# Fifteen threshold-search steps are moved from the projections of the sliding branch into its attention, and the memory branch gets a second bank for its value products

## The chip, the cores and the metric

The kernel runs on one core of a Trainium2 chip. The metric is the device time of one execution in microseconds (us), lower is better. A profiled execution also gives a trace, with the start and the length of every instruction on TensorE (PE, and PEld for its weight loads), VectorE (DVE), ScalarE (ACT), GpSimd (POOL) and of the DMA queue that SyncE (SP) feeds.

## What is computed

One layer of a streaming encoder on 2048 tokens of width 1024, in float32. Cut to what matters here:

```python
proj = rmsnorm(x, g_in) @ w_in        # split into the columns of three branches
y_a = sliding window attention with sinks (8 heads of 64, 2 key heads, chunks of 64)
y_b = sparse attention: for every query the 256 keys with the highest index score
y_c = attention over 256 memory tokens (4 heads of 128)
u   = einsum('bsnc,ncd->bsnd', stack([y * silu(z) for each branch]), w_branch)
out = rmsnorm(x + (sum over branches of sigmoid(gate) * u) @ w_out, g_final)
```

The 256 best keys of a query are found by a search for a threshold: 32 steps, one for each bit of a 32-bit number. A step sets a trial bit, counts for every query how many scores pass it, and keeps or drops the bit. Steps depend on each other: a step starts with the counts of the one before.

## The kernel before

The tokens are worked through in four groups (g = 0 to 3) of 512 tokens, each of four tiles of 128. One function, `order_of_work`, writes the order of all steps of a group as one list, and every engine walks through this list with its own instructions. An engine executes strictly in this order; semaphores join the engines.

**A projection unit** is one output block of 128 columns: 24 matmuls into one accumulation bank ("L887" in the trace), float32 split into a high and a low part, three products per block of rows. ACT and DVE then empty the bank. The eight accumulation banks are: five shared by projections (`pj`) and scores (`s`), rotating, by default three for `pj` (0, 1, 2) and two for `s` (3, 4); one, PV, for the value products of attention; two, TR, for transposes.

**In a group the order is:** the units of the index and the index scores; one search step; the four query units of the memory branch (`cq`), a search step behind each; attention of the memory branch (branch "c", 4 items, one per head); two units of `z_a`, a search step behind each; the list of `turned` units of the sliding branch (`ak`, `av`, four `q`, then two more `z_a`), with a search step behind each of the first five; attention of the sliding branch (branch "a", 8 items); units of the sparse branch and its attention ("b"). All 32 steps must be done when "b" begins. 11 of them lie ahead of the turned units, 5 beside these, 16 in attention "a" (`PER_A = 2` for each of 8 items).

**A search step** is, on DVE, `settled` (L1517 and L1521: keep or drop the bit of the step before, for which it waits for that step's counts) and the new trial threshold (L1529), then two counts (L1510, tiles 0 and 1); on ACT two sign passes with a summed output (L1052, tiles 2 and 3), each over as many scores as the tile has admissible keys (384 and 512 in group 0, 896 and 1024 in group 1, 1408 and 1536 in group 2).

**A turned unit** with rotary goes through a chain: DVE multiplies the bank with sines (L1473) and cosines (L1476), ACT takes the high part fH (L1072), POOL the low part fL (L1218), PE swaps halves (L918, L919), DVE adds (L1363), ACT (L1142) and DVE (L1635) write the result ("halve"). PE issues the swap of a unit behind the matmuls of the next unit.

**An attention item** in "a" or "c": PE makes scores into a bank (L806 to L809 in "a", L813 to L815 in "c"); DVE takes the maxima (`maxima`, L1397 to L1405); ACT takes exponentials (`exps`, L1023 and L1027); PE transposes the result in two halves j = 0, 1 (L786); ACT copies the high part (`turned_hi`, ptH, L1041), DVE the low part (`turned_lo`, ptL, L1428); PE multiplies with the values into PV (`products`, L854), one half behind the transposes; DVE takes the result out (`gated`, L1450 in "c", L1459 in "a"). Gate and output units of other branches are woven between on PE, and their banks are emptied behind on ACT (L1086) and DVE (L1485). For every item i and half j the engines' own order is:

- ACT: ptH(i, j); with j = 1 the exponentials of item i + 1; the sign passes of this half's steps; then the emptying of woven units.
- DVE: ptL(i, j); with j = 0 `gated` of item i - 1 and the maxima of item i + 1; the counts of this half's steps; then woven units.

An item's steps are shared out by `half_of(parts, j)`, which is `parts[j * len(parts) // 2:(j + 1) * len(parts) // 2]`: of two steps one falls to each half, of three one to the first and two to the second.

In "c", all scores wait until the last query unit has been emptied by DVE, and the first products of an item wait until `gated` of the item before has emptied PV.

Of the kernel before, what the change touches and what calls it, by code (L numbers as in the profile page):

```python
# [12 lines left out]
P = 128  # L13
# [64 lines left out]
def order_of_work():  # L78
# [70 lines left out]
    def turned(specs, beside=(), counting=None, selecting=None, tables=False, finishing=None):  # L149

        units = []
        for n_unit in range(len(specs) + 1):
            if n_unit < len(specs):
                role, src, col, more = specs[n_unit]
                units.append(unit(role, src, col, **more))
            elif beside:
                role, src, col, more = beside[0]
                unit(role, src, col, **more)
            if n_unit:
                st = units[n_unit - 1]  # L160
                if st.role in ("av", "mv", "kv", "kiw"):
                    steps.append(Step("turn", unit=st, tr=take("tr")))
                    f_freed.append(("tr_full", n["tr"]))
                if st.role in ROPED:
                    swaps.append(take("tr"))
# [32 lines left out]
    def finish(g, first=0, last=2 * NT):  # L198

        for half in range(first, last):  # L200
            steps.append(Step("finish", g=g, tr=take("tr"), i=half, evac=last_out.evac))
# [8 lines left out]
    def norm(source, g, first=0, last=KC):  # L210

        for k in range(first, last):
            steps.append(Step("norm", source=source, g=g, i=n["normed"], k=k, tr=take("tr")))
# [17 lines left out]
    def attention(branch, g, units, front, end, used=None):  # L231
# [10 lines left out]
        for tt, h in items:  # L242
            it = Step("item", tt=tt, h=h, pv=take("pv"), chunks=[], exps=[])
            it.i = len(group.items)
# [23 lines left out]
            it.tr, it.p = take("tr", it.groups), take("p", it.groups)  # L268
            group.items.append(it)
            it.parts = counted(g, {"a": PER_A, "c": PER_C}[branch]) if branch != "b" else None  # L270
            if (branch, h) == ("b", 3) or (branch, tt) == ("a", 1) or branch == "c":
                it.scale = take("tr")
# [41 lines left out]
    steps.append(Step("inverse", tr=take("tr")))  # L314
# [9 lines left out]
    for g in range(NG):  # L324
# [34 lines left out]
        for role, src, col, more in z_a[:2]:  # L359
# [3 lines left out]
               + [("q", "w_in", A_Q + i * P, dict(g=g, i=i)) for i in range(4)], beside=z_a[2:], counting=g)  # L363
# [31 lines left out]
        for m in range(KC):  # L395
# [7 lines left out]
            elif g + 1 == NG and m >= KC // 2:  # L403
                first = 2 * (m - KC // 2)
                steps.append(Step("finish", g=g, tr=take("tr"), i=first, evac=half_out.evac))
    finish_last(NG - 1)
    return steps, every, pj_bank, s_bank, s_freed, x_freed, f_freed, swaps


def hybrid_block(nc, x, mem, positions, g_in, w_in, attn_sinks, g_mem, w_mem_kv, w_branch, w_out,  # L410
                 g_final, out):
    steps, units, pj_bank, s_bank, s_freed, x_freed, f_freed, swaps = order_of_work()
# [15 lines left out]
    with ctx:  # L428
# [193 lines left out]
        bank = [ctx.enter_context(nc.psum_tensor(f"bank{i}", [P, T], F32)) for i in range(5)]  # L622
        PJ, SC = [bank[i] for i, _ in pj_bank], [bank[i] for i, _ in s_bank]
        PV = ctx.enter_context(nc.psum_tensor("PV", [P, T], F32))
        TR = [ctx.enter_context(nc.psum_tensor(f"TR{i}", [P, T], F32)) for i in range(2)]
# [12 lines left out]
        freed_by = {n: S[n] for n in ("act_pj", "dve_pj", "act_s", "dve_s", "p_exp", "pool_x", "tr_full")}  # L638
# [139 lines left out]
        def _(pe):  # L778
            def transposes(tr, blocks, first=0):

                if tr >= 2:
                    pe.wait_ge(S["tr_free"], tr - 1)
                for at_col, src in blocks:
                    k, m = src.shape[0], int(np.prod(src.shape[1:]))
                    bank = TR[tr % 2][0:m, at_col:at_col + k]
# [3 lines left out]
            def scores(it, branch, g, chunks=None):  # L789
                if branch != "c":  # L790
                    pe.wait_ge(S["stack_lo"], it.k)
                for e, c, size, s in it.chunks if chunks is None else [it.chunks[n] for n in chunks]:
                    wait_bank(s_bank, s)
# [37 lines left out]
            def products(it, branch, j):  # L831

                if j == 0 and it.pv:
                    pe.wait_ge(S["dve_pv"], it.pv)
# [3 lines left out]
                bank = PV  # L838
# [26 lines left out]
            def projected(st, first, last):  # L865
# [6 lines left out]
                for n in range(first, last):  # L872
                    half, k, i = n // 12, n % 12 // 3, n % 3
                    row = k if up else half * BC + k
                    if n % 12 == 0:
# [4 lines left out]
                        if up or half == 0:  # L880
                            wait_bank(pj_bank, st.u + half)
# [15 lines left out]
            for st in steps:  # L897
# [15 lines left out]
                elif st.kind == "rope":  # L913
                    lanes = rows_of(st.unit)
                    pe.wait_ge(S["tr_free"], st.tr - 1)
                    pe.wait_ge(S["f_lo"], st.k + 1)
                    bank = TR[st.tr % 2][lanes, :]
# [5 lines left out]
                elif st.kind == "index":  # L923
# [4 lines left out]
                    for n, (tt, h, c, size, banks, _) in enumerate(st.parts):  # L928
                        for first, part, s in banks:
                            wait_bank(s_bank, s)  # L930
# [43 lines left out]
        def _(act):  # L974
# [57 lines left out]
            def turned_hi(it, branch, j):  # L1032
# [8 lines left out]
                nc.scalar.activation(ptH[place][:, cols], TR[tr % 2][:, cols], ACT.Copy).then_inc(S["pt_hi"], 1)  # L1041
# [60 lines left out]
            for st in steps:  # L1102
# [23 lines left out]
                elif st.kind == "norm":  # L1126
# [3 lines left out]
                    nc.scalar.activation(hH[:, k, 0:nt * P], TR[st.tr % 2][:, 0:nt * P], ACT.Copy,  # L1130
# [157 lines left out]
        def _(dve):  # L1288
# [56 lines left out]
            def turned_values(un, tr):  # L1345

                dve.wait_ge(S["tr_full"], tr + 1)
                cols = TR[tr % 2][:, 0:NT * P].rearrange("p (t c) -> p t c", t=NT)
# [9 lines left out]
            def rotated(st):  # L1358
# [4 lines left out]
                TT(turn[lanes, st.k % 4, :], TR[st.tr % 2][lanes, :], turn[lanes, st.k % 4, :], ALU.add).then_inc(S["tr_free"], 1)  # L1363

            def window_values(un, tr):

                dve.wait_ge(S["tr_full"], tr + 1)
                if un.role == "av":
                    src = TR[tr % 2][:, :].rearrange("p (n a c) -> p n a c", a=2, c=HD)
                    parts = [(src[:, 0:2], wv_early[:, 1:3]), (src[:, 2:4], wv_late[:, :])]  # L1370
                    parts = [(values, to[:, :, :, 0:HD], to[:, :, :, HD:P]) for values, to in parts]
                else:
                    hi, lo = (m[:, :, un.h * P:(un.h + 1) * P] for m in (mVH, mVL))
                    parts = [(TR[tr % 2][:, 0:MEM].rearrange("p (n c) -> p n c", c=P), hi, lo)]
# [47 lines left out]
            def turned_lo(it, branch, j):  # L1422
# [5 lines left out]
                TT(ptL[place][:, cols], TR[tr % 2][:, cols], ptH[place][:, cols].bitcast(F32), ALU.subtract).then_inc(S["tr_free"], 1)  # L1428

            def scaled(it, branch):  # L1430
# [4 lines left out]
                bank = TR[it.scale % 2][:, :]  # L1435
# [6 lines left out]
            def gated(it, branch):  # L1442
# [4 lines left out]
                bank = PV  # L1447
# [151 lines left out]
            for st in steps:  # L1599
# [6 lines left out]
                elif st.kind == "norm":  # L1606
                    k, nt = st.k, 2 if st.source == "mem" else NT
                    dve.wait_ge(S["h_hi"], st.i * KC + k + 1)
                    STT(hL[:, k, 0:nt * P], TR[st.tr % 2][:, 0:nt * P],  # L1609
# [4 lines left out]
                elif st.kind == "inverse":  # L1614
                    dve.wait_ge(S["tr_full"], st.tr + 1)
                    nc.vector.tensor_copy(freqs[:, :], TR[st.tr % 2][:, 0:1]).then_inc(S["tr_free"], 1)
# [101 lines left out]
                elif st.kind == "finish":  # L1718
# [5 lines left out]
                    TT(row, TR[st.tr % 2][:, :], row, ALU.add).then_inc(S["tr_free"], 1)  # L1724
# [30 lines left out]
```

## Time and profile before

| | |
|---|---|
| three runs | 2771.76, 2772.98, 2774.68 us (median 2772.98) |
| the profiled execution | 2779.62 us, of which the span from first to last instruction is 2777.7 us |
| busy share of the span | PE 91%, DVE 64%, ACT 49%, POOL 15% |
| mean granted TensorE clock | 0.974 of full speed |
| chain that ended last | PE 51%, DVE 21%, ACT 15%, no releaser seen ("issue") 10% |

The busy shares are means over stages with different limits, so that a stage is read by its own rows: the windows view gives for a stretch its length, the busy time of PE, PEld, DVE, ACT and POOL with the number of instructions, the granted TensorE clock (1.00 is full), the DMA share and GB/s; the timeline gives start, length and order of the instructions, with the idle time ahead of one and who ended it in brackets; the waits view gives who waited for whom: us in total, times, longest.

### The profile page before, as it was taken

Reading aid. Unit: us, or ns where it says so; the run is one execution under the profiler, and the core shown is the slowest. Engines: PE = TensorE matmul, PEld = TensorE weight load, DVE = VectorE, ACT = ScalarE, POOL = GpSimd, SP = SyncE. Lnnn points to the kernel's source line nnn. Section 1 sums busy time; section 2 is a strip of 40 time slices with the busy share of each in tenths; the row PEclk is TensorE's granted clock in tenths of the full one; section 3 lists DMA queues with packets and bytes.
Section 4 is the critical chain, followed back from the end, with each engine's and each line's share of the span. In section 5 each row is a group of like instructions: output and inputs, shape, how many; then the busy total and the mean of one; then the engine's idle time right before and its main releaser. Section 6 shows DMA issues by size and latency. Waiting matters only on the chain.

```text
span 2777.7 us, 37283 instructions
## 1 busy us (share of the span) xinstructions
PE 2523.1 (91%) x13093; PEld 2097.9 (76%) x13093; DVE 1787.0 (64%) x3597; ACT 1372.4 (49%) x2769; POOL 411.3 (15%) x397
## 2 busy tenths in 40 slices
PE   5998999998999999998899999999988878888997
PEld 5776888776778888887677778888666667777886
DVE  6567676224767777227778788732688888766642
ACT  5455644343646444225656545522576673444441
POOL 5424353440000000100000000010000000000000
PEclk8999999999999999999999999999999999999999
DMA  5656585785353521564243421156424324111125
GB/s 177 217 181 213 167 281 151 254 276 174 134 169 121 169 84 62 197 223 156 99 156 110 149 94 47 46 177 224 168 90 129 107 92 159 61 54 54 56 84 187
DMA packets 172585, 399.36 MB, mean 144 GB/s; under 512 B 13808, under 2 KB 96752, under 8 KB 162416
## 3 DMA queue, kind: packets, MB, share of 16 engines
q1 hardware_dynamic: 172400, 396.96, 43.3%
q8 instruction: 107, 1.75, 0.2%
q14 instruction: 78, 0.64, 0.1%
HBM read 308.31 MB, written 88.60 MB: 143 GB/s over the span
## 4 chain that ended last, share of the span: by engine, by line
PE 51%; DVE 21%; ACT 15%; issue 10%; DMA 1%; POOL 1%; DVEq 0%; SPq 0%; ACTq 0%; POOLq 0%
PE bank L887 37%; PE PV L854 5%; PE TR L786 5%; ACT signs L1052 4%; ACT prob L1027 3%; ACT prob L1017 3%; DVE ptL L1428 2%; ACT ptH L1041 2%; DVE score L1649 2%; DVE nmx L1397 2%; DVE prob L1387 2%; PE bank L797 2%; PE bank L798 1%; DVE zs L1459 1%; DVE flags L1575 1%
## 5 line engine op out<-in xcount | busy, mean ns | idle before, releaser
L887 PE MATMUL bank<-hH,pairs 128*128 128x512 f32 (+1 forms) x3584 | 1156.4, 393 | 17.3 <-DVE zs L1491 7.6
L887 PEld LDWEIGHTS bank<-hH,pairs 128*128 128x128 f32 x3584 | 677.8, 191 | 155.5 <-issue 18.2
L887 PE MATMUL bank<-hL,pairs 128*128 128x512 f32 (+2 forms) x1792 | 702.6, 392 | 0.0
L1052 ACT ACTIVATE signs<-score,bits 128x384 int8<-128x384 f32 (+7 forms) x256 | 335.8, 1312 | 214.3 <-DVE bits L1529 201.3
L1428 DVE TENSOR_TENSOR ptL<-TR,ptH 128x512 fp32r<-128x512 f32 (+1 forms) x384 | 257.1, 671 | 274.1 <-ACT ptH L1041 270.8
L887 PEld LDWEIGHTS bank<-hL,pairs 128*128 128x128 f32 (+1 forms) x1792 | 342.3, 191 | 64.5
L1041 ACT ACTIVATE ptH<-TR 128x512 fp32r<-128x512 f32 (+1 forms) x384 | 220.0, 577 | 342.2 <-PE TR L786 341.1
L1510 DVE TENSOR_SCALAR_CACHE_REDUCE above<-score,bits 128x256 uint8<-128x256 f32 (+10 forms) x280 | 348.2, 1244 | 9.5
L786 PE MATMUL TR<-identR,prob 128*128 128x128 f32 x1480 | 231.6, 278 | 77.8 <-ACT prob L1027 49.4
L786 PEld LDWEIGHTS TR<-identR,prob 128*128 128x128 f32 x1480 | 179.2, 141 | 149.7 <-ACT prob L1027 63.1
L887 PE MATMUL bank<-ysH,pairs 128*128 128x512 f32 x768 | 256.7, 397 | 9.2 <-issue 5.2
L1208 POOL TENSOR_TENSOR pairs<-raw,pairs 128x512 fp32r<-128x512 f32 x164 | 218.8, 1343 | 311.5 <-ACT pairs L986 311.1
L854 PE MATMUL PV<-ptH,vS 128*64 128x256 f32 x1096 | 228.9, 301 | 19.9 <-DVE zs L1459 19.6
L1017 ACT ACTIVATE prob<-prob,lows 128x512 f32<-128x512 f32 (+8 forms) x256 | 189.6, 744 | 44.8 <-DVE lows L1387 44.5
L887 PE MATMUL bank<-mergedH,pairs 128*128 128x512 f32 x512 | 168.0, 399 | 9.2 <-DVE hL L1609 4.8
L887 PEld LDWEIGHTS bank<-ysH,pairs 128*128 128x128 f32 x768 | 146.3, 191 | 38.3 <-issue 6.1
L986 ACT ACTIVATE pairs<-raw 128x512 fp32r<-128x512 f32 x164 | 100.8, 621 | 122.0 <-DMA raw<-in_w_in 58.3
L854 PEld LDWEIGHTS PV<-ptH,vS 128*64 128x64 f32 x1096 | 135.3, 136 | 26.1 <-DVE zs L1459 25.7
L854 PE MATMUL PV<-ptL,vS 128*64 128x256 f32 x548 | 153.1, 279 | 0.0
L887 PE MATMUL bank<-ysL,pairs 128*128 128x512 f32 x384 | 152.2, 396 | 0.0
L1225 POOL TENSOR_TENSOR merged<-merged,sg 128x512 f32<-128x512 f32 x56 | 76.5, 1369 | 467.0 <-DVE sg L1485 467.0
L1218 POOL TENSOR_TENSOR fL<-fT,fH 128x512 fp32r<-128x512 f32 (+1 forms) x52 | 66.5, 1279 | 500.3 <-ACT fH L1072 500.3
(210 smaller groups left out, 3636.1 us busy)
## 6 DMA issues: line engine op xcount, KB each, us to landing
pairs<-w_split SPq DMA_DIRECT2D x444, 512.0 KB, 3.5
w_split<-pairs SPq DMA_DIRECT2D x74, 1024.0 KB, 5.0
raw<-in_w_in SPq DMA_DIRECT2D x106, 256.0 KB, 5.6
xs<-in_x SPq DMA_DIRECT2D x4, 2048.0 KB, 9.0
rows<-in_x SPq DMA_DIRECT2D x16, 512.0 KB, 4.9
table<-trig SPq DMA_DIRECT2D x48, 128.0 KB, 3.2
raw<-in_w_branch SPq DMA_DIRECT2D x24, 256.0 KB, 5.6
out<-rows SPq DMA_DIRECT2D x3, 2048.0 KB, 7.5
```

The lines of the kernel that those rows point to most:

```text
L786: last = nc.tensor.transpose(bank, src, identR[first:first + k, first:first + k].bitcast(F32))
L854: last = nc.tensor.matmul(bank[0:v.shape[1], col], v, pr[:, p], start=(j == 0 and b == 0 and i == 0), stop=(last_block and i == 2), skip_g ...
L887: done = nc.tensor.matmul(PJ[st.u + half * up][0:min(st.width, P), 0:st.n_tok], lhs, rhs[:, row, 0:st.n_tok], start=(n % 12 == 0 and (up o ...
L986: nc.scalar.activation(hi_of(un)[:, half], blocks_of(raw[wt % 2][:, :, :], un)[:, half], ACT.Copy).then_inc(S["hi_ready"], 1)
L1017: nc.scalar.activation(part, part, ACT.Exp, bias=low, scale=-1.0, accum_out=sums[:, i, col:col + 1]).then_inc(S["p_exp"], 1)
L1027: last = nc.scalar.activation(held(it)[:, first + o:first + o + 256], SC[s][:, o:o + 256], ACT.Exp, bias=nmx[:, it.m % 2, i:i + 1], scale= ...
L1041: nc.scalar.activation(ptH[place][:, cols], TR[tr % 2][:, cols], ACT.Copy).then_inc(S["pt_hi"], 1)
L1052: nc.scalar.activation(signs[:, 0:keys], score[:, tt, 0:keys], ACT.Sign, bias=thr.bitcast(F32)[:, tt:tt + 1], scale=-1.0, accum_out=cnt[:, ...
L1208: nc.gpsimd.tensor_tensor(lo_of(un)[:, half], blocks_of(raw[wt % 2][:, :, :], un)[:, half], hi_of(un)[:, half].bitcast(F32), ALU.subtract) ...
L1225: nc.gpsimd.tensor_tensor(sum_m, sum_m, gate_of(st.gates[half]), ALU.add).then_inc(S["pool_x"], 1)
L1428: TT(ptL[place][:, cols], TR[tr % 2][:, cols], ptH[place][:, cols].bitcast(F32), ALU.subtract).then_inc(S["tr_free"], 1)
L1510: link(TS(above[:, 0:keys], score[:, tt, 0:keys], of.bitcast(F32)[:, tt:tt + 1], 0.0, compare, ALU.add, accum_out=cnt[:, tt:tt + 1]))
```

## The change

Three edits in the plan, and what they need in the instructions:

1. In groups 0 to 2 no search step stands beside the turned units of the sliding branch any more. Attention "a" takes three steps per item in these groups, in place of two, until 32 are done: 11 + 7 x 3 = 32, so items 0 to 6 have three steps and item 7 none. Group 3 stays as it was.
2. In "c", the scores of head h wait for query unit h alone.
3. In "c", the value products take turns between PV (bank 5) and bank 2, and projection units have banks 0 and 1 alone meanwhile. Behind "c" the projections rotate over 0, 1, 2 again, and a unit that gets bank 2 waits for the `gated` that emptied it.

The transpose banks are now handed out by the same bookkeeping (`take_turned`); the rule by which they alternate and what they wait for is the same.

```diff
+    def take_turned(k=1):
+        for _ in range(k):
+            take_bank("tr", ("tr_free", take("tr") + 1))
+        return n["tr"] - k
...
-    last_use, kinds, turn_of = [None] * 5, dict(pj=(0, 1, 2), s=(3, 4)), dict(pj=0, s=0)
-    pj_bank, s_bank = [], []
-
-    def three_for_scores(yes):
+    last_use, turn_of = [None] * 8, dict(pj=0, s=0, pv=0, tr=0)
+    kinds = dict(pj=(0, 1, 2), s=(3, 4), pv=(5,), tr=(6, 7))
+    banks_of = dict(pj=[], s=[], pv=[], tr=[])
+
+    def three_for_scores(yes, values=False):
         kinds["pj"], kinds["s"] = ((0, 1), (2, 3, 4)) if yes else ((0, 1, 2), (3, 4))
+        kinds["pv"] = (5,)
+        if values:
+            kinds["pj"], kinds["pv"] = (0, 1), (5, 2)

     def take_bank(kind, freed):
         bank = kinds[kind][turn_of[kind] % len(kinds[kind])]
         turn_of[kind] += 1
-        (pj_bank if kind == "pj" else s_bank).append((bank, last_use[bank]))
+        banks_of[kind].append((bank, last_use[bank]))
         last_use[bank] = freed
...
             it = Step("item", tt=tt, h=h, pv=take("pv"), chunks=[], exps=[])
+            take_bank("pv", ("dve_pv", n["pv"]))
...
-            it.parts = counted(g, {"a": PER_A, "c": PER_C}[branch]) if branch != "b" else None
+            it.parts = counted(g, PER_C if branch == "c" else PER_A if g == NG - 1 else PER_A + 1) if branch != "b" else None
...
+        queries = []
         for i in range(4):
-            queries = unit("cq", "w_in", C_Q + i * P, i=i)
+            queries.append(unit("cq", "w_in", C_Q + i * P, i=i).used)
             select_bits(g, PER_UNIT)
-        attention("c", g, branch_units(2, g, 0, 2), 12, 0, queries.used)
+        three_for_scores(False, values=True)
+        attention("c", g, branch_units(2, g, 0, 2), 12, 0, queries)
+        three_for_scores(False)
...
         turned([("ak", "w_in", A_K, dict(g=g)), ("av", "w_in", A_V, dict(g=g))]
-               + [("q", "w_in", A_Q + i * P, dict(g=g, i=i)) for i in range(4)], beside=z_a[2:], counting=g)
+               + [("q", "w_in", A_Q + i * P, dict(g=g, i=i)) for i in range(4)], beside=z_a[2:],
+               counting=g if g == NG - 1 else None)
...
             def scores(it, branch, g, chunks=None):
                 if branch != "c":
                     pe.wait_ge(S["stack_lo"], it.k)
+                else:
+                    pe.wait_ge(S["dve_pj"], it.x.used[it.h])
...
             def products(it, branch, j):
-                if j == 0 and it.pv:
-                    pe.wait_ge(S["dve_pv"], it.pv)
+                if j == 0:
+                    wait_bank(banks_of["pv"], it.pv)
...
                     if st.branch == "c":
-                        pe.wait_ge(S["dve_pj"], st.used)
                         if st.g:
                             pe.wait_ge(S["mem_in"], 16 * st.g)
```

## Rows read from the trace of the kernel before

**Rows 1.** Windows: first `z_a` unit to first scores of "a", groups 0, 1, 2.

```profile
186.90:259.60 72.70, 62.10 (x255) 48.85 (x253) 49.52 (x92) 34.38 (x71) 31.43 (x24) 0.95 0.70 224
762.80:826.30 63.50, 58.16 (x255) 46.89 (x253) 42.92 (x94) 31.25 (x55) 6.38 (x5) 1.00 0.53 174
1387.00:1456.00 69.00, 62.22 (x254) 50.11 (x253) 51.44 (x94) 39.08 (x56) 6.37 (x5) 0.93 0.48 159
```

**Rows 2.** Waits of PE in these stretches, groups 0 and 2.

```profile
PE TR L918 <- POOL fL L1218: 9.9, 5, 3.3
...
PE TR L918 <- POOL fL L1218: 6.8, 3, 2.9
```

**Rows 3.** The chain, group 0: two turned units of the sparse branch.

```profile
388.55 5.44 PE bank L887 x24
...
394.45 5.44 PE bank L887 x24
```

**Rows 4.** Windows: attention "a", groups 0 and 2.

```profile
259.00:357.70 98.70, 96.21 (x551) 82.42 (x550) 65.88 (x198) 64.10 (x185) 33.46 (x32) 1.00 0.61 192
...
1456.00:1567.20 111.20, 100.92 (x551) 86.98 (x550) 91.86 (x193) 75.11 (x157) 3.01 (x8) 0.95 0.34 112
```

**Rows 5.** Timeline, ACT: exponentials of items 2 and 7, groups 0, 1, 2.

```profile
285.57 0.19 ACT L1023 ACTIVATE esnk<-snk 128x4 f32<-128x4 f32 x1
...
344.69 0.20 ACT L1023 ACTIVATE esnk<-snk 128x4 f32<-128x4 f32 x1
...
852.90 0.19 ACT L1023 ACTIVATE esnk<-snk 128x4 f32<-128x4 f32 x1
...
913.03 0.20 ACT L1023 ACTIVATE esnk<-snk 128x4 f32<-128x4 f32 x1
...
1484.95 0.19 ACT L1023 ACTIVATE esnk<-snk 128x4 f32<-128x4 f32 x1
...
1553.62 0.20 ACT L1023 ACTIVATE esnk<-snk 128x4 f32<-128x4 f32 x1
```

**Rows 6.** Timeline, "a" in group 2: ACT and DVE around one step.

```profile
1503.64 0.58 ACT L1041 ACTIVATE ptH<-TR 128x512 fp32r<-128x512 f32 x1
...
1504.32 0.69 DVE L1428 TENSOR_TENSOR ptL<-TR,ptH 128x512 fp32r<-128x512 f32 x1 [1.42 <-ACT ptH L1041]
...
1507.80 0.15 DVE L1517 TENSOR_TENSOR bits<-small 128x4 int32<-128x4 f32 x1
...
1508.39 1.47 ACT L1052 ACTIVATE signs<-score,bits 128x1408 int8<-128x1408 f32 x1 [4.17 <-DVE bits L1529]
...
1511.47 0.19 ACT L1052 ACTIVATION_READ_ACCUMULATOR signs<-score,bits 128x1 f32 x1
1511.56 0.58 ACT L1086 ACTIVATE sg<-bank 128x512 f32<-128x512 f32 x1
```

**Rows 7.** Timeline, ACT in "a": one step's signs, groups 1 and 0.

```profile
873.76 1.04 ACT L1052 ACTIVATE signs<-score,bits 128x896 int8<-128x896 f32 x1 [4.17 <-DVE bits L1529]
...
876.08 0.58 ACT L1086 ACTIVATE sg<-bank 128x512 f32<-128x512 f32 x1
...
329.99 0.62 ACT L1052 ACTIVATE signs<-score,bits 128x384 int8<-128x384 f32 x1 [4.10 <-DVE bits L1529]
...
331.46 0.58 ACT L1086 ACTIVATE sg<-bank 128x512 f32<-128x512 f32 x1
```

**Rows 8.** Timeline, DVE in group 0 while POOL splits weights.

```profile
198.51 1.21 DVE L1521 SCALAR_TENSOR_TENSOR bits<-bits 128x4 int32<-128x4 int32 x1
```

**Rows 9.** Groups by line: PE in "c", all four groups.

```profile
L813 PE MATMUL bank<-memkv,qst 128*128 128x256 f32 x64 | 19.7, 308 | 7.3 <-DVE qst L1495 7.3
...
L854 PE MATMUL PV<-ptH,memkv 128*128 128x512 f32 x64 | 23.8, 454 | 9.0 <-DVE zs L1450 9.0
```

**Rows 10.** Timeline, DVE in "c" of group 2.

```profile
1350.60 1.42 DVE L1397 TENSOR_REDUCE nmx<-bank 128x2 f32<-128x512 f32 x2
...
1388.90 0.69 DVE L1450 TENSOR_TENSOR zs<-PV,zs 128x512 f32<-128x512 f32 x1
```

More of the change, by code:

```diff
@@ L161, in turned @@
                 if st.role in ("av", "mv", "kv", "kiw"):
-                    steps.append(Step("turn", unit=st, tr=take("tr")))
+                    steps.append(Step("turn", unit=st, tr=take_turned()))
                     f_freed.append(("tr_full", n["tr"]))
                 if st.role in ROPED:
-                    swaps.append(take("tr"))
+                    swaps.append(take_turned())
                     steps.append(Step("rope", unit=st, k=st.k, tr=swaps[-1], first=(st is units[0])))
@@ L200, in finish @@
         for half in range(first, last):
-            steps.append(Step("finish", g=g, tr=take("tr"), i=half, evac=last_out.evac))
+            steps.append(Step("finish", g=g, tr=take_turned(), i=half, evac=last_out.evac))
     def finish_last(g):
@@ L212, in norm @@
         for k in range(first, last):
-            steps.append(Step("norm", source=source, g=g, i=n["normed"], k=k, tr=take("tr")))
+            steps.append(Step("norm", source=source, g=g, i=n["normed"], k=k, tr=take_turned()))
         if last == KC:
@@ L313, in order_of_work @@
     norm("mem", 0)
-    steps.append(Step("inverse", tr=take("tr")))
+    steps.append(Step("inverse", tr=take_turned()))
     prepare("x", 0)
@@ L404, in order_of_work @@
                 first = 2 * (m - KC // 2)
-                steps.append(Step("finish", g=g, tr=take("tr"), i=first, evac=half_out.evac))
+                steps.append(Step("finish", g=g, tr=take_turned(), i=first, evac=half_out.evac))
     finish_last(NG - 1)
-    return steps, every, pj_bank, s_bank, s_freed, x_freed, f_freed, swaps
+    return steps, every, banks_of, s_freed, x_freed, f_freed, swaps
 def hybrid_block(nc, x, mem, positions, g_in, w_in, attn_sinks, g_mem, w_mem_kv, w_branch, w_out,
                  g_final, out):
-    steps, units, pj_bank, s_bank, s_freed, x_freed, f_freed, swaps = order_of_work()
+    steps, units, banks_of, s_freed, x_freed, f_freed, swaps = order_of_work()
     x_v = x[0].rearrange("(g t p) d -> g p t d", t=NT, p=P)
@@ L620, in hybrid_block @@
         mVL = memkv[:, 3072:4096].rearrange("p (t n) -> p t n", t=2)
[L622 to L625, printed above, removed]
+        bank = [ctx.enter_context(nc.psum_tensor(name, [P, T], F32))
+                for name in ("bank0", "bank1", "bank2", "bank3", "bank4", "PV", "TR0", "TR1")]
+        PJ, SC, PV, TR = ([bank[i] for i, _ in banks_of[kind]] for kind in ("pj", "s", "pv", "tr"))
         names = """mem_rows_in x_in rows_in half_done small_in gfin_in raw_in0 raw_in1 pair_out0 pair_out1
@@ L637, in hybrid_block @@
         block = ctx.enter_context(nc.Block())
-        freed_by = {n: S[n] for n in ("act_pj", "dve_pj", "act_s", "dve_s", "p_exp", "pool_x", "tr_full")}
+        freed_by = {n: S[n] for n in ("act_pj", "dve_pj", "act_s", "dve_s", "p_exp", "pool_x", "dve_pv", "tr_full", "tr_free")}
         def blocks_of(tile, un):
@@ L880, in projected @@
                         if up or half == 0:
-                            wait_bank(pj_bank, st.u + half)
+                            wait_bank(banks_of["pj"], st.u + half)
                     if st.moving == "m" and st.m == 0 and i == 0:
@@ L1040, in turned_hi @@
                 cols = slice(0, width(it, j, branch))
-                nc.scalar.activation(ptH[place][:, cols], TR[tr % 2][:, cols], ACT.Copy).then_inc(S["pt_hi"], 1)
+                nc.scalar.activation(ptH[place][:, cols], TR[tr][:, cols], ACT.Copy).then_inc(S["pt_hi"], 1)
             def signs_of(g, bits_done):
@@ L1427, in turned_lo @@
                 place, cols = place_of(it, j)[0], slice(0, width(it, j, branch))
-                TT(ptL[place][:, cols], TR[tr % 2][:, cols], ptH[place][:, cols].bitcast(F32), ALU.subtract).then_inc(S["tr_free"], 1)
+                TT(ptL[place][:, cols], TR[tr][:, cols], ptH[place][:, cols].bitcast(F32), ALU.subtract).then_inc(S["tr_free"], 1)
             def scaled(it, branch):
@@ L1434, in scaled @@
                     dve.wait_ge(S["dve_pv"], it.pv - 1)
-                bank = TR[it.scale % 2][:, :]
+                bank = TR[it.scale][:, :]
                 if branch == "b":
@@ L1446, in gated @@
                     dve.wait_ge(S["tr_free"], it.scale + 1)
-                bank = PV
+                bank = PV[it.pv]
                 if branch == "c":
@@ L1723, in _ @@
                     row = rows[:, tt, half * T:(half + 1) * T]
-                    TT(row, TR[st.tr % 2][:, :], row, ALU.add).then_inc(S["tr_free"], 1)
+                    TT(row, TR[st.tr][:, :], row, ALU.add).then_inc(S["tr_free"], 1)
                 elif st.kind == "row_scale":
```

33 lines of the change are left out of this document (16 added, 17 removed).

## The prediction

> **What bounds the kernel now.** I read by stage. First the windows of the two stretches between which search steps are moved. From the first `z_a` unit to the first scores of "a" 72.7, 63.5 and 69.0 us pass in groups 0, 1 and 2 [rows 1], and the waits view puts 9.9 us of PE's idle time in group 0 and 6.8 us in group 2 on POOL's fL, the end of the rotary chain [rows 2]. DVE is late there: it takes the next unit's sines only after counts and `halve`. What PE could do shows in the turned units of the sparse branch, which have no search step beside them: starts 5.90 us apart, 5.44 us of it the 24 matmuls [rows 3]. So this stretch has slack to win.
>
> Then attention "a". PE is busy for 96.2 of 98.7 us in group 0, and for 100.9 of 111.2 in group 2 [rows 4], which looks like a PE bound. The spacing of the items says otherwise. Between the exponentials of items 2 and 7, five items, pass 59.1, 60.1 and 68.7 us in groups 0, 1 and 2 [rows 5]: 11.82, 12.03 and 13.73 us an item. PE's work per item is the same in all groups; what grows is the sign passes. One step's two passes hold ACT for 1508.39 to 1511.56, 3.17 us, in group 2 [rows 6], 2.32 us in group 1 and 1.47 us in group 0 [rows 7]. From group 1 to 2 that is 0.85 us a step, 1.70 for the two steps of an item, and the item grows by 1.70. So both steps lie on the ring that sets the item's length: ptH, ptL, `gated` and maxima on DVE, settle, signs A, ptH, exponentials, signs B, next ptH. ACT's only idle time in it, 4.17 us ahead of signs A [rows 6], is waiting for DVE. By the same rule group 0's item would be 1.70 us shorter than group 1's and is 0.21 us shorter; ACT also splits incoming weights there, in the same queue, to which I put the other 1.5 us, so that its ring is as full. I take all three groups as bound by this ring, PE in second place.
>
> **The change, part by part.**
>
> *A third step in "a".* It goes into half 1, behind signs B, where ACT has nothing else to do before the next ptH. It can't overlap with B, since it needs B's counts. Its length on the ring: until ACT's accumulator read has ended, 0.10 us past the start of the next instruction (1511.47 + 0.19 against 1511.56); the signal to DVE, 0.10 us as from ptH to ptL (1503.64 + 0.58 to 1504.32); settle and trial, 1507.80 to 1508.39, 0.59 us; and its own signs [rows 6]. So 0.79 us and the signs: 3.96, 3.11 and 2.26 us in groups 2, 1 and 0. DVE's counts run beside the signs and are shorter.
>
> How often: the exponentials of item 7 stand behind the third steps of items 0 to 5, so they come 6 x 3.96 = 23.8, 18.7 and 13.6 us later. At the end, item 6's third step delays ptH of item 7 once more, but item 7 has no steps, so its second half comes sooner; until its last products I count +2.6, +1.3 and +0.4 us: in group 2 the first products of item 7 start 3.05 us late behind their ptL, and those of its second half no longer wait for theirs (0.41 us won). In all 26.4, 20.0 and 14.0 us, together +60.4. Bounds: with settle and signals hidden, signs alone, 6 x (3.17 + 2.32 + 1.47) = +42. Above, in group 0, settle can meet POOL: one of its small operations took 1.21 us in place of 0.16 [rows 6, 8], which for seven steps is up to 7 x 1.05 = +7, so +68. I take +60, since B ends when POOL's splits of that item should be over.
>
> *No steps beside the turned units.* PE's own work in the stretch is ten units of 5.44 us and some 0.46 us for each of six swaps or turns (5.90 - 5.44) [rows 3]: 57.2 us. DVE's chain for a unit is then shorter than a unit, so PE sets the pace, as it does in the sparse branch [rows 3]. The gain is at most 72.7 - 57.2 = 15.5, 6.3 and 11.8 us [rows 1]. In group 0 weights still stream in from outside and are split by ACT and POOL in the same queues (POOL busy 31.4 of 72.7 us), so I take 12.5 there. At least, PE's waits alone: 9.9 and 6.8 [rows 2], and 63.5 - 58.2 = 5.3 in group 1 [rows 1], 22 in all, less 2 for weights. I take 12.5 + 6.3 + 11.8 = -30.6, between -20 and -33.6. The stage's clock of 0.95 and 0.93 returns to full in it, which these differences contain.
>
> *Scores wait for their own query.* PE waited 7.3 us in four groups for the last query's low part [rows 9]; the change takes this wait off the head of PE's queue, where the scores, the woven gate and all later items stand behind it. What ends the head of "c" is DVE: it takes the last query, then that place's search step, then the maxima of item 0. In group 2 the maxima follow the counts without a gap, 1350.60 after a read at 1350.48 [rows 10]; the scores were long there, so the bounds are 0 and, if they were not, -7.3. Earlier scores move PE's idle time behind them: nothing. In group 1 the first woven gate unit falls on the last query's bank (it is projection 106 of the plan, 106 mod 2 = 0; the last query is 105, 105 mod 3 = 0), so PE waits there all the same. A longer single idle time may cost some clock: 0 to 3 us, I take +1.
>
> *Two value banks.* PE waited 9.0 us in four groups for PV to be emptied [rows 9]. Within "c" PE then waits for the next exponentials, which come from DVE and ACT, so an earlier product shortens nothing; only at the last item PE runs on freely: some 0.6 us a group. But what follows needs a bank. Counting projections in the plan, the first `z_a` unit is number 22, 108, 194 and 280 of them; modulo 3 it gets banks 1, 0, 2 and 1. In groups 0 and 3 this is the bank of the second woven gate, emptied on ACT behind the signs just when PE arrives, so the 0.6 us is lost; in group 1 the bank is free, -0.6. In group 2 it is bank 2, which item 3 held: it waits until `gated` ends at 1388.90 + 0.69 = 1389.59 [rows 10], where before it started at 1387.0 [rows 1]: +2.6. The sum is +2.0; between -9.0 (all waits won) and +5.
>
> The Trainium skill has a rule that speaks for more (Perfetto Trace Analysis, Optimization Strategy): the same gap repeating on the engine that should be saturated can mean too few buffers for the next tile. By it the repeated wait for PV is the bank's fault and the term would be -9.0; by the rows it is DVE's and ACT's pace, and +2.0.
>
> *Transpose banks*: the same waits as before, 0.
>
> Sum: 60.4 - 30.6 + 1 + 2.0 = +33 us. On the profiled execution's 2779.6 that is 2813; the three runs' median is 6.6 us lower, so the forecast is 2773 + 33 = 2806.
>
> **The rivals.**
>
> *The third step is hidden.* If ACT's 4.17 us [rows 6] could take it, or PE were the bound as its busy share suggests, "a" would keep its length and only the gains stay: -30.6 + 3 = 2745. It speaks for this that PE is 97% busy in "a" of group 0; against it, that the spacing follows the signs to 0.01 us, and that the 4.17 us lie ahead of signs A, not behind B. It decides itself at the spacing: faster, if items stay at 12 and 13.7 us.
>
> *Groups 0 and 1 hide it, group 2 pays.* Their items are near 12 us, close to PE's work. Then +26.4 - 30.6 + 3 = -1, 2772, no change.
>
> *The waits in "c" are worth their length.* 7.3 + 9.0 us [rows 9] won in place of +3: 2806 - 19 = 2787. For it speaks only that PE is idle there; against it, DVE's unbroken row ahead of the maxima. This is the case that the skill's rule on repeated gaps would bring.
>
> *PE goes cold and becomes the bound.* The longer ring leaves PE idle for some 6 us per item in group 2. The mean clock there is already 0.95 [rows 4], so PE is at its lower level, 1.2 of 2.4 GHz, for a tenth of the stretch. PE's work per item is at most 11.8 us, group 0's spacing [rows 5]; wholly at the lower level it would be 23.6, over the new ring of 13.73 + 3.96 = 17.7 by 5.9 us; six items, +35: 2841. Against it: PE works for several us on end in each item. The Trainium skill has this as a rule (TensorE: Matmul & The Clock Gate, HAM oscillation): a loop whose waits are long enough puts the clock down every time round, and every burst starts cold. The 0.95 agrees that some bursts do.
>
> **How the numbers follow.** The forecast case has 78 of 100, with its own range from +42 - 33.6 to +68 - 20 + 8, some +9 to +55 with all terms at one end, and +17 to +46 with terms that don't err together. The hidden step has 7, the half-hidden one 4, the waits in "c" 7, the cold PE 4. The range 2787 to 2822 leaves out the hidden, the half-hidden and the cold case, 15 in 100, and some of the forecast's tails. By 0.2% (5.5 us, about what a measurement of this kernel tells from no change): faster 0.08, same 0.05, slower 0.87.
>
> **What would show it.** The exponentials of "a" 17.7, 15.1 and 14.1 us apart in groups 2, 1 and 0, and unchanged in group 3; signs C starting 0.8 us behind the end of signs B, with nothing on ACT between. The stretch of rows 1 near 60, 57 and 60 us, with PE's waits for fL gone but one of 1 to 2 us in group 0. In "c" of group 2, PE idle for some 2.6 us ahead of `z_a` on a release by L1450. I am wrong if the spacing in groups 1 and 2 stays, or if `z_a` to "a" doesn't shorten.

## The result, and the profile after

The change makes the kernel slower: 2815.33 us median of five runs (2815.02 to 2819.07) against 2774.68 before (five runs, 2771.76 to 2787.04), a ratio of 1.0145 with a 95% interval of 1.0132 to 1.0158, that is +37 to +44 us. The forecast was 2806, +33 on a median of 2773.

TensorE executes the same instructions in the same order in both kernels, since the search needs none of it. So the time by which it reaches a mark later than before says where the 40 us arise. Its start times in the two timelines, in us:

| mark | group 0 | group 1 | group 2 | group 3 |
|---|---|---|---|---|
| first index scores, before | 114.46 | 684.26 | 1290.37 | 1993.49 |
| the same, after | 114.40 | 688.01 | 1310.79 | 2031.77 |
| first `z_a` unit, before | 186.91 | 762.83 | 1386.98 | 2105.13 |
| the same, after | 188.66 | 767.29 | 1410.09 | 2147.12 |
| first scores of "a", before | 259.63 | 826.31 | 1456.26 | 2177.76 |
| the same, after | 248.16 | 824.45 | 1468.81 | 2219.67 |
| first swap in the sparse branch, before | 382.04 | 950.38 | 1591.60 | 2326.37 |
| the same, after | 384.58 | 968.91 | 1631.52 | 2368.24 |

The differences between neighbouring marks give the terms of the sum:

| term, us | forecast | groups 0, 1, 2, 3 | measured |
|---|---|---|---|
| third step in "a" | +60.4 | +14.0, +20.4, +27.4, 0 | +61.8 |
| no steps beside the turned units | -30.6 | -13.2, -6.3, -10.6, -0.1 | -30.2 |
| memory queries and "c" (both waits) | +3.0 | +1.8, +0.7, +2.7, +3.7 | +8.9 |
| all else, where no code changed | 0 | | -4.7 |
| spans, 2813.5 - 2777.7 | +33 | | +35.8 |

Windows of the kernel after: from `z_a` to the scores of "a" and then "a" itself, groups 0, 1, 2, and the head of "c" in group 3 (length, busy PE, PEld, DVE, ACT, POOL, granted clock).

```profile
188.60:248.20 59.60, 57.90 (x255) 47.32 (x256) 33.32 (x58) 28.19 (x52) 31.36 (x24) 1.00 0.86 277
767.20:824.40 57.20, 57.20 (x256) 47.35 (x255) 31.05 (x61) 21.67 (x36) 6.45 (x5) 1.00 0.58 192
1410.00:1468.80 58.80, 58.71 (x254) 48.51 (x255) 31.16 (x57) 21.76 (x33) 6.45 (x5) 0.97 0.55 178
...
248.20:360.20 112.00, 99.33 (x550) 85.08 (x549) 71.10 (x232) 71.51 (x204) 33.54 (x32) 0.97 0.54 168
824.40:944.50 120.10, 104.38 (x550) 89.25 (x550) 88.72 (x230) 76.68 (x180) 2.99 (x8) 0.93 0.31 102
1468.80:1607.10 138.30, 110.49 (x550) 93.35 (x549) 110.96 (x230) 94.60 (x180) 2.99 (x8) 0.89 0.27 88
...
2100.00:2110.00 10.00, 3.04 (x14) 2.41 (x13) 6.40 (x11) 6.15 (x13) 0.00 (x0) 0.80 0.18 59
2110.00:2120.00 10.00, 9.77 (x55) 8.50 (x53) 7.34 (x13) 6.35 (x13) 0.61 (x1) 0.85 0.01 2
```

Without steps the stretch takes 59.6, 57.2 and 58.8 us where [rows 1] had 72.7, 63.5 and 69.0, and PE is busy all through it. "a" is 112 to 138 us long where [rows 4] had 98.7 and 111.2 in groups 0 and 2, and PE's busy share in it falls.

PE's waits after, groups 0 and 2, from `z_a` to "a":

```profile
PE TR L934 <- POOL fL L1233: 1.3, 1, 1.3
...
PE bank L903 <- DVE zs L1465: 3.1, 1, 3.1
```

Of the 9.9 and 6.8 us of [rows 2] one wait of 1.3 is left, in group 0. New is the 3.1 us in group 2: the first `z_a` unit waits for `gated` to empty bank 2.

ACT after: the exponentials of items 2 and 7 in groups 0 to 3, which answer to [rows 5].

```profile
275.68 0.19 ACT L1038 ACTIVATE esnk<-snk 128x4 f32<-128x4 f32 x1
346.04 0.20 ACT L1038 ACTIVATE esnk<-snk 128x4 f32<-128x4 f32 x1
853.70 0.19 ACT L1038 ACTIVATE esnk<-snk 128x4 f32<-128x4 f32 x1
929.41 0.20 ACT L1038 ACTIVATE esnk<-snk 128x4 f32<-128x4 f32 x1
1501.46 0.19 ACT L1038 ACTIVATE esnk<-snk 128x4 f32<-128x4 f32 x1
1590.32 0.20 ACT L1038 ACTIVATE esnk<-snk 128x4 f32<-128x4 f32 x1
2251.35 0.19 ACT L1038 ACTIVATE esnk<-snk 128x4 f32<-128x4 f32 x1
2328.55 0.20 ACT L1038 ACTIVATE esnk<-snk 128x4 f32<-128x4 f32 x1
```

Five items take 70.36, 75.71 and 88.86 us: 14.07, 15.14 and 17.77 each. Forecast were 14.1, 15.1 and 17.7. Group 3, which was not changed, keeps its 15.44.

ACT and DVE around the third step of one item in group 2, which answers to [rows 6]:

```profile
1522.53 1.57 ACT L1067 ACTIVATE signs<-score,bits 128x1536 int8<-128x1536 f32 x1
1524.02 0.19 ACT L1067 ACTIVATION_READ_ACCUMULATOR signs<-score,bits 128x1 f32 x1
1524.30 0.16 DVE L1532 TENSOR_TENSOR bits<-small 128x4 int32<-128x4 f32 x1 [0.92 <-ACT signs L1067]
1524.90 1.47 ACT L1067 ACTIVATE signs<-score,bits 128x1408 int8<-128x1408 f32 x1 [0.70 <-DVE bits L1544]
1526.50 1.58 ACT L1067 ACTIVATE signs<-score,bits 128x1536 int8<-128x1536 f32 x1
1527.98 0.19 ACT L1067 ACTIVATION_READ_ACCUMULATOR signs<-score,bits 128x1 f32 x1
1528.08 0.58 ACT L1056 ACTIVATE ptH<-TR 128x512 fp32r<-128x512 f32 x1
```

Signs C start 0.79 us behind the end of signs B (0.09 us past the start of the accumulator read at 1524.02, where the next instruction began in [rows 6]), nothing stands between on ACT, and the ptH that they hold up follows them directly: 1528.08 - 1524.11 = 3.97 us, where the forecast had 0.79 and 3.96.

### The profile page after: what moved, and what is told of

It is laid out like the page before. It is cut to its first block, busy times and chain, and to the rows that moved or that the text cites. A ratio compares the mean times of both kernels' runs of the same rounds, so it can differ in the third digit from the quotient of the medians.

```text
span 2813.5 us, 37301 instructions
## 1 busy us (share of the span) xinstructions
PE 2536.0 (90%) x13093; PEld 2111.6 (75%) x13093; DVE 1772.9 (63%) x3597; ACT 1374.6 (49%) x2769; POOL 410.8 (15%) x397
## 4 chain that ended last, share of the span: by engine, by line
PE 52%; DVE 20%; ACT 17%; issue 10%; DMA 1%; POOL 0%; DVEq 0%; SPq 0%; ACTq 0%
PE bank L903 39%; ACT signs L1067 6%; PE TR L800 5%; PE PV L870 4%; ACT prob L1042 3%; ACT prob L1032 3%; DVE ptL L1443 2%; ACT ptH L1056 2%; DVE nmx L1412 2%; DVE score L1664 2%; DVE prob L1402 2%; PE bank L813 1%; PE bank L814 1%; DVE zs L1474 1%; DVE flags L1590 1%
```

## The experiments

All were timed beside the kernel before on the same chip. "Against before" is the ratio times 2775 us, with its 95% interval.

### The parts of the change one by one

**The search alone.** The two edits in "c" undone:

```diff
-        three_for_scores(False, values=True)
+        three_for_scores(False)
-        attention("c", g, branch_units(2, g, 0, 2), 12, 0, queries)
+        attention("c", g, branch_units(2, g, 0, 2), 12, 0, queries[-1:] * 4)
```

> The search part alone: no steps beside the turned units in groups 0 to 2, three per item in "a"; "c" as before. Read from the two traces, the stretches from z_a to "a" gave back 13.2 + 6.3 + 10.6 = 30.1 us and "a" grew by 14.0 + 20.4 + 27.4 = 61.8. Theory of the prediction (the third step lies on the ring of the item, the steps beside the turned units are half paid): +31.7 us against the kernel before, some 1.1%. Rival (the two parts depend on each other: the longer "c" starts the stretch late, so that part of the loss in "a" came from "c"): clearly less than +31, say +20, and items in "a" less than 17.7, 15.1 and 14.1 us apart in groups 2, 1 and 0.

Measured: ratio 1.0120 (1.0102 to 1.0139), +33 us (28 to 39). Items in "a" are 17.8, 15.1 and 14.1 us apart in groups 2, 1 and 0. They are as far apart as with the edits in "c", and this part carries most of the result.

**The own query alone.** The search as before, one value bank:

```diff
-            it.parts = counted(g, PER_C if branch == "c" else PER_A if g == NG - 1 else PER_A + 1) if branch != "b" else None
+            it.parts = counted(g, PER_C if branch == "c" else PER_A) if branch != "b" else None
-        three_for_scores(False, values=True)
+        three_for_scores(False)
-               counting=g if g == NG - 1 else None)
+               counting=g)
```

> Only the first edit in "c": the scores of a head wait for their own query; one value bank, search as before. Prediction: 0, with up to 3 us of clock, +1. Theory now, from the trace after: the scores come 1.4 to 2.5 us sooner, DVE takes the maxima no sooner, PE stands idle once for up to 7 us and comes back at its lower clock, so that the second item's scores and transposes are late: +1.6, +1.3, 0 and +1.9 us in groups 0 to 3, together +4 to +5. Rival (the wait for the last query was worth its length): -7.3 us.

Measured: ratio 1.0005 (0.9993 to 1.0016), +1.4 us (-1.9 to +4.4). The 7.3 us of [rows 9] are not won. PE's timeline at the head of "c", group 0, in this run, and the window there, first in the kernel before, then in this run:

```profile
153.29 0.28 PE L831 MATMUL bank<-memkv,qst 128*128 128x256 f32 x1
...
159.81 1.09 PE L800 MATMUL TR<-identR,prob 128*128 128x128 f32 x4 [3.49 <-ACT prob L1042]
160.56 0.56 PE L829 MATMUL bank<-memkv,qst 128*128 128x256 f32 x1
160.92 0.41 PE L830 MATMUL bank<-memkv,qst 128*128 128x256 f32 x1
```

```profile
154.00:164.00 10.00, 8.24 (x51) 7.10 (x52) 6.16 (x15) 4.88 (x15) 2.98 (x3) 1.00 0.63 197
154.00:164.00 10.00, 6.51 (x31) 5.63 (x30) 5.35 (x14) 4.57 (x14) 2.55 (x3) 0.83 0.60 192
```

The first item's scores are done sooner, then PE stands idle for 3.49 us in one piece, where the kernel before has one wait of 1.48 us ahead of the scores and one of 1.72 us behind them. The granted clock falls to 0.83 from 1.00, and a score matmul of the second item takes 0.41 us where one of the first takes 0.28. In group 3 of the full change the one idle time is 6.96 us, and the windows above show 0.80 and 0.85.

**The own query with a longer gate unit ahead.** As the last, and

```diff
-        attention("c", g, branch_units(2, g, 0, 2), 12, 0, queries)
+        attention("c", g, branch_units(2, g, 0, 2), 24, 0, queries)
```

> Scores of a head wait for their own query, and the first woven gate unit stands whole (24 matmuls for 12) ahead of the first item, so that PE works 2.7 us longer while it waits for DVE. Theory (the earlier scores cost because PE stands idle in one piece and comes back cold): the idle time ahead of the first transposes falls from 7 to 4 us and the second item's scores run at full clock; against the run with the query's wait alone -2 to -4 us, level with the kernel before. Rival (the loss there is chance of the clock): no difference, or slower, because 24 woven matmuls fill the later gaps instead of 36.

Measured: ratio 1.0007 (0.9994 to 1.0020), +1.9 us (-1.7 to +5.6). PE in group 0:

```profile
158.81 0.65 PE L800 MATMUL TR<-identR,prob 128*128 128x128 f32 x4 [0.78 <-ACT prob L1042]
159.22 0.36 PE L829 MATMUL bank<-memkv,qst 128*128 128x256 f32 x1
159.42 0.28 PE L830 MATMUL bank<-memkv,qst 128*128 128x256 f32 x1
```

The mechanism shows: 0.78 us idle for 3.49, and the scores at 0.28. The -2 to -4 us expected against the run before it are not seen in the time, whose intervals are wider than that. The traces do tell the two apart, if one starts from a mark that the edits leave where it was. The first maxima of "c" start 4.4, 4.3, 5.4 and 7.8 us after the start of the last memory query's last matmul in groups 0 to 3, to within 0.03 us in every kernel of this table, own query or not. From these maxima to the first `z_a` unit, in us:

| kernel | group 0 | group 1 | group 2 | group 3 |
|---|---|---|---|---|
| before | 30.35 | 32.32 | 36.38 | 40.04 |
| three others with "c" as before | 30.31 to 30.34 | 32.29 to 32.31 | 36.41 to 36.44 | 38.72 to 41.56 |
| own query | 31.88 | 33.83 | 36.82 | 41.73 |
| own query, longer gate | 30.08 | 31.60 | 35.64 | 39.55 |
| two banks | 30.57 | 31.75 | 37.59 | 41.74 |
| two banks, rotation set on | 29.79 | 31.75 | 34.32 | 38.37 |
| the full change | 32.12 | 33.03 | 39.95 | 42.11 |

The same code agrees to 0.1 us in groups 0 to 2 and scatters by 2.8 us in group 3. In groups 0 to 2 the own query costs 1.5, 1.5 and 0.4 us, 3.5 in all, and the longer gate gives back 5.2 us in these stretches, so that it ends 1.7 us ahead of the kernel before there.

**Two value banks alone.** The search and the wait for the last query as before:

> Only the second edit in "c": two value banks, projections on banks 0 and 1 meanwhile; all scores wait for the last query, search as before. Prediction and theory: 0 in groups 0 and 3, -0.6 in group 1, +2.6 in group 2, where the first z_a unit waits for bank 2: together +2 to +2.8 us. Rival (the repeated wait for the value bank is the bank's fault): -9.0 us.

Measured: ratio 1.0008 (0.9996 to 1.0019), +2.2 us (-1.1 to +5.3). PE, first `z_a` unit of group 2:

```profile
1384.95 0.47 PE L903 MATMUL bank<-hH,pairs 128*128 128x512 f32 x1 [3.11 <-DVE zs L1465]
```

The -9.0 are out, and group 2 pays for bank 2. What became of the waits for `gated` shows in PE's waits in "c" of group 1, first in the kernel before, then in this run:

```profile
PE TR L786 <- ACT prob L1027: 4.0, 4, 1.7
PE PV L854 <- DVE zs L1450: 1.4, 1, 1.4
...
PE TR L800 <- ACT prob L1042: 4.4, 4, 1.7
PE bank L870 <- DVE ptL L1443: 0.9, 1, 0.9
```

None is for `gated` any more, and the sum is 5.4 us before and 5.3 now. Over all four groups, from the first scores of "c" on, PE waits 35.8 us before; now it waits 35.9, and another 5.4 right ahead of `z_a` (0.6, 3.1 and 1.7 in groups 0, 2 and 3). The products wait for their own ptL instead, which the forecast had not named; it had them wait for exponentials alone.

**Two value banks, rotation set on.** One line more:

```diff
         attention("c", g, branch_units(2, g, 0, 2), 12, 0, queries[-1:] * 4)
         three_for_scores(False)
+        turn_of["pj"] += (banks_of["pj"][-2][0] - turn_of["pj"]) % 3
```

> As banks_alone, and behind "c" the projections' rotation is set on so that the first z_a unit gets the bank of the first woven gate, which has long been emptied. Theory: the wait of 3.1 us in group 2 and that of 0.6 us in group 0 go away and PE runs on at the end of "c": some -0.6 us a group, -2 to -2.5 against the kernel before, which five rounds will hardly tell from no change; the trace shows no wait ahead of z_a. Rival (a second value bank costs elsewhere in "c", since projections have only two): +2 as with banks_alone.

Measured: ratio 0.9998 (0.9985 to 1.0011), -0.6 us (-4.2 to +3.1); no wait ahead of `z_a` is left. The time tells neither size nor direction; in the table above the run is 0.6, 0.6 and 2.1 us ahead of the kernel before in groups 0 to 2, where -0.6 a group was expected.

**The five steps left out**, which prices the two sides of the move apart (the semaphore counts that go with 27 steps are changed too and not shown):

```diff
-               counting=g)
+               counting=g if g == NG - 1 else None)
-                select_bits(g, SEARCHED)
+                select_bits(g, SEARCHED if g == NG - 1 else 0)
```

> The kernel before with the five steps beside the turned units of groups 0 to 2 left out altogether (the search there has 27 of 32 steps; the thresholds lack their last five bits). It prices the two sides of the move apart. Theory: the stretches from z_a to "a" give back 13 + 6.3 + 11 us and "a" keeps its length: -30 us; then the third step in "a" costs 33 + 30 = 63 us by the run with the search alone. Rival (the steps beside the turned units also held up the first items of "a", or their gain is eaten by the first item, which waits for DVE): -25 or -35.

Measured: ratio 0.9883 (0.9867 to 0.9898), -32.5 us (-37 to -28). Items of "a" stay 13.7, 12.0 and 11.8 us apart. With the search alone at +33, the third step in "a" costs 33.3 + 32.5 = 66 us, within some 7 us by the two intervals; the forecast was 60, the trace of the full change gives 62, that of the search alone by the same marks 65.

### The move the other way

If a step in "a" costs a full turn of the ring, a step taken out of it should win one.

**One step moved from "a" to the place behind ak**, on the kernel before:

```diff
                 units.append(unit(role, src, col, **more))
+                if counting is not None and not n_unit:
+                    select_bits(counting, 1)
...
-            it.parts = counted(g, {"a": PER_A, "c": PER_C}[branch]) if branch != "b" else None
+            it.parts = counted(g, PER_C if branch == "c" else 1 if it.i == 3 else PER_A) if branch != "b" else None
```

> The kernel before with one step of "a" moved the other way, to the place behind the key unit ak, where DVE stood idle for 4.4 us in group 2 and 3.7 in group 3; item 3 of "a" has one step for two. If only the ring of ptH, DVE and signs set the items' length, item 3 would be shorter by a whole step, 2.3, 3.1, 4.0 and some 4.9 us in groups 0 to 3, less 1 us in group 3 where the step is longer than the gap: -13 us. If PE's own work of an item (96.2 us of matmuls for eight items in group 0, some 11.9 us each) comes right behind the ring, item 3 can shrink only to that: 0, 0.2, 1.8 and 3.5, less 1: -4 to -5 us. I expect the second.

Measured: ratio 0.9963 (0.9952 to 0.9974), -10.3 us (-13.3 to -7.2). My choice of -4 to -5 was wrong. The exponentials of items 3 and 4, group 2, then group 3:

```profile
1490.31 0.19 ACT L1025 ACTIVATE esnk<-snk 128x4 f32<-128x4 f32 x1
1499.79 0.20 ACT L1025 ACTIVATE esnk<-snk 128x4 f32<-128x4 f32 x1
...
2216.88 0.19 ACT L1025 ACTIVATE esnk<-snk 128x4 f32<-128x4 f32 x1
2227.68 0.20 ACT L1025 ACTIVATE esnk<-snk 128x4 f32<-128x4 f32 x1
```

They are 9.48 and 10.80 us apart, where the kernel before has 13.95 and 15.66, and well under the 11.9 that I took for PE's own work. The exponentials run ahead, and PE catches up later: in group 0 its scores come 0.6 to 0.7 us sooner with each later item, until 2.4 us are won. By PE's marks "a" wins 2.4, 2.7, 3.3 and 5.2 us, near the ring's price of 2.3, 3.1, 4.0 and some 4.9, and in group 3 the step behind ak costs 2.2.

**A version put together from this**: the step behind ak, two value banks with the rotation set on as above, and one more step moved in group 2:

```diff
-            it.parts = counted(g, {"a": PER_A, "c": PER_C}[branch]) if branch != "b" else None
+            it.parts = counted(g, PER_C if branch == "c" else 1 if it.i == 3 or (g, it.i) == (2, 5) else PER_A) if branch != "b" else None
-            select_bits(g, PER_UNIT)
+            select_bits(g, 2 if (g, i) == (2, 0) else PER_UNIT)
```

> A version put together from what the runs showed: five steps beside the turned units as before, one more behind ak in all groups and a second one behind the first memory query in group 2, so that item 3 (in group 2 items 3 and 5) of "a" has one step; scores of "c" wait for the last query as before; two value banks with the rotation set on so that z_a finds its bank empty. By the prices: -4.5 for ak, -1.8 + 0.3 for the second memory query, -2 for the banks: -8 us. Rival (the extra steps delay the rotary chain of ak, and with it the turned units): 0 or slower.

Measured: 2758.17 us, ratio 0.9943 (0.9930 to 0.9956), -16 us (-19 to -12). It beats both kernels, and by twice the -8 expected. Most of that miss is the step behind ak, put at -4.5 there and -10.3 by its own run.

**A second step a group**, in groups 0 and 1 as well (`(2, 0)` and `(2, 5)` widened to `g < 3`):

> steps_in_holes with a second step behind the first memory query in groups 0 and 1 as well, so that items 3 and 5 of "a" have one step in groups 0 to 2. Theory after the last runs: an item with one step lets the exponentials run ahead, and PE catches up by some 0.6 us (group 0) to 1 us (group 1) with each later item, until the step's price on the ring is won, 2.4 and 2.8 us; after the step taken from item 5 three items are left to catch up in: -2 and -2.5, together some -4.5 us against steps_in_holes, -20 against the kernel before. Rival (PE sets the pace once one step is gone): no further gain, -16.

Measured: ratio 0.9942 (0.9928 to 0.9955), -16 us (-20 to -12): no further gain to be seen, where -20 was expected. From the exponentials of item 0 to those of item 7 group 0 wins 2.9 us for 2.4, so the second step is worth 0.5 there, and in front of "c" its place costs 1.9.

**Seven steps out of "a" of group 0:**

> steps_in_holes with six more steps of group 0 taken out of "a" and put behind its memory queries and its first two z_a units, so that items 1 to 7 have one step each. If only the ring set the items, group 0 would win 7 x 2.3 = 16 us instead of 2.4, -13 us against steps_in_holes. If PE's own work comes right behind, it can win only what PE catches up with, 0.57 us an item as the scores of items 4 to 7 moved in step_behind_ak, 8 x 0.57 = 4.6 us in all: -2 against steps_in_holes, less what the six steps cost in front of "a" (POOL and ACT split weights there). I expect the second: -2 to +2 against steps_in_holes.

Measured: ratio 0.9986 (0.9976 to 0.9996), -3.9 us (-6.7 to -1.1), some 12 us worse than the version it starts from, where -2 to +2 was expected. "a" of group 0:

```profile
269.80:365.00 95.20, 94.83 (x549) 82.50 (x550) 55.49 (x148) 56.60 (x159) 33.91 (x32) 1.00 0.64 199
```

Here PE is the bound, busy for 94.83 of 95.20 us, with the items from the third on 11.0 to 11.4 us apart. "a" wins 2.8 us and no more, where the ring alone would have given 16, and the six steps in front of it cost 10.8 us against the version it starts from, a price that the expectation had left open.

## Why the prediction was right, point by point

**The bound.** Right. The items of "a" hung on the ring through DVE and ACT, not on PE, although PE was 97% busy in group 0. The spacing after follows the ring to 0.1 us in three groups, the step moved the other way wins nearly the ring's price, and PE comes into its own only at 11.0 to 11.4 us an item. What the forecast put to ACT's weight splits in group 0 stands in the trace of the kernel before: 14 passes of 0.62 us (L986) between the exponentials of items 2 and 7, 8.6 us, where the signs take 8.6 us less than in group 1, which has no such pass. That the third step is hidden, wholly or in two groups, is refuted by the same numbers.

**The third step.** Right: +61.8 for +60.4 by the marks, 66 by the runs. What was under-sized is the tail: from item 7's exponentials to its last products the three groups lose 1.2, 2.2 and 3.2 us for 0.4, 1.3 and 2.6. The way to item 7 came out at +12.8, +18.2 and +24.2 for 13.6, 18.7 and 23.8, over-sized by 0.9 in all.

**The turned units.** Right: -30.2 for -30.6, with one wait for fL left in group 0, and the clock back at 1.00, 1.00 and 0.97.

**The waits in "c".** The mechanism was right and the size wrong. DVE's row ahead of the maxima did not move (the 4.4, 4.3, 5.4 and 7.8 us above), so the earlier scores won nothing, and the longer idle time cost clock. The term was mis-sized: in groups 0 to 2 alone, from the maxima on, the full change costs 1.8, 0.7 and 3.6 us, 6.0 in all, for a forecast of +3.0 over four groups. The own query is the larger miss, +3.5 for +1 and over its bound of 3; what an idle time costs in clock had been taken from no row. The two banks by themselves cost +0.2, -0.6 and +1.2 for 0, -0.6 and +2.6: in group 2 the wait for bank 2 is 3.1 us (forecast 2.6), but the bank also wins some 2 us there, as the run with the rotation set on shows. The parts add up to 4.3; why the full change costs 1.9 us more than their sum in group 2 stays open. The runs of the parts, +1.4 and +2.2, contradict neither these numbers nor +3. The Trainium skill's rule on repeated gaps (Perfetto Trace Analysis, Optimization Strategy) names too few buffers as a possible cause; here it was not the cause, for with a second bank the gaps keep their sum (35.8 and 35.9 us) and only their releaser changes.

**The cold PE.** The clock did fall, from 1.00 to 0.97 in group 0 and from 0.95 to 0.89 in group 2. It did not become the bound: the items are as long as the ring, 17.77 us for 17.7 in group 2. The Trainium skill's rule (TensorE: Matmul & The Clock Gate, HAM oscillation) fits what the clock did; no row here shows that it set the time of "a".

**The 7.6 us between 33 and 40.6.** The marks give +1.4 for the third step, +0.4 for the turned units and +5.9 for "c". The three measured terms sum to 40.5, near the 40.65 between the medians. That the spans differ by 35.8 only, near the forecast's 33, is luck: -4.7 arises in code that no one touched, -6.1 of it behind the last mark of group 3 and +1.4 ahead of it, and the profiled execution of the kernel before was 4.9 us over the median of its five runs. Of the +5.9, 0.8 arises ahead of the last memory query's last matmul, where nothing changed. Group 3's share of the rest, 2.1 us, can't be told from scatter, since the same code takes 38.7 to 41.6 us there (the full change 42.1).

## What to carry to other kernels

Price a piece of work where it is taken from and where it goes: the fifteen steps cost 30 us beside the turned units and 62 to 66 in the attention, because there each one lengthens a closed ring by its whole serial length, hand-offs included. Read the bound from how an item's spacing changes with the size of one part, not from a busy share: at 97% PE was still second. A wait that is taken away is worth only what the waiter lets start earlier on the path, and one short item counts nearly in full if the engine behind it can catch up over the next. Compare two traces from the nearest mark that the change leaves where it was: over a whole stretch the same code scattered by 7 us, from such a mark by 0.1 in three groups of four.

## What the runs showed that was not expected

Untouched code got another clock in another trace. From the first index scores to the first `z_a` unit, over four groups, four kernels that leave this part as it was (before, the search alone, five steps left out, the step behind ak) take 359.3, 363.0, 355.6 and 363.0 us. The same ten microseconds of group 3, from the end of the index scores into the first memory query, in the run with the search alone and in the run with the five steps left out:

```profile
2065.90:2075.90 10.00, 6.59 (x22) 5.12 (x22) 7.63 (x13) 5.63 (x7) 0.00 (x0) 0.83 0.25 83
```

```profile
1996.04:2006.04 10.00, 6.59 (x29) 5.32 (x29) 7.61 (x13) 6.21 (x8) 0.00 (x0) 1.00 0.33 107
```

PE is as long busy in both but gets through 22 matmuls in one and 29 in the other, at a granted clock of 0.83 and 1.00. Over all twelve kernels the same place has 1.00 four times, 0.83 six times and 0.66 twice, and from the first index scores to the first scores of "c" group 3 takes 68.7 us in the one run and 67.0 in the other. Each kernel was profiled once, so whether the kernel or chance decides is not shown; the kernel before, timed 23 times over in one round, ran from 2769.9 to 2782.0 us. A place like this is worth some 1.7 us, and two traces compared over a whole stretch do not settle terms of that size.
